# A hybrid attention and expert layer: late expert loads reordered, last pair in the common order, residual loads issued earlier

### What does this kernel compute?

```
h2 = x * (1 + scale2) + shift2                      # 512 tokens x 1024, float32
# group top-1 of 4, then expert top-2 of 8 in that group -> combine[token, expert]
for g in range(N_GROUPS):                           # 32 experts in all
    hid = silu(einsum('td,edf->tef', h, w_gate[g])) * einsum('td,edf->tef', h, w_up[g])
    y = y + einsum('tef,te,efd->td', hid, combine[:, g], w_down[g])
x = layer_norm(ALPHA * x + gate2 * y, ln2_g, ln2_b)
```

### What does the change do?

From the ninth expert on, SyncE issues the gate and up loads of an expert ahead of the down load of an earlier one: three experts behind at first, one behind from expert 23 on. The special order of the last pair is taken out on ScalarE, VectorE and TensorE. The residual loads `x1_back` wait for the four matmuls of `norm_rows` instead of `gates(30)`.

```diff
--- before.py
+++ after.py
@@ -470,14 +470,15 @@
             for i in (2, 3):
                 sp.wait_ge(st_x1[i], 16)
             load_gu_part(GU_RING - 1, 1)
-            for n in range(GU_RING, NE - 2):
+            load_gu(GU_RING)
+            dn_next = DN_RING
+            for n in range(GU_RING + 1, NE):
                 load_gu(n)
-                load_dn(n - GU_RING + DN_RING)
-            load_dn(NE - 4)
-            load_dn(NE - 3)
-            for n in (NE - 2, NE - 1):
-                load_gu(n)
-                load_dn(n)
+                behind = 3 if n < 22 else 2 if n == 22 else 1
+                while dn_next <= n - behind:
+                    load_dn(dn_next)
+                    dn_next += 1
+            load_dn(NE - 1)
 
 
             sp.wait_ge(flag_ready, 1)
@@ -495,7 +496,7 @@
                 sp.wait_ge(scattered[0], 16 * (NPAIR // Y_RING + NOVP))
 
 
-            sp.wait_ge(gu_done, NE - 1)
+            sp.wait_ge(n2_done, 4)
             for i in TAIL:
                 sp.dma_start(x1_back[:, i], x1_dram.rearrange("(i p) n -> i p n", p=P)[i]).then_inc(ld_x1[i], 16)
             for n in range(Y_RING):
@@ -818,10 +819,6 @@
                 silu(2 * j, 0)
                 if j == NPAIR - 3:
                     norm_rows()
-                if j == NPAIR - 1:
-                    hid_t(2 * j, 0)
-                    silu(2 * j + 1, 1)
-                    return
                 hid_t(2 * j, 0)
                 silu(2 * j + 1, 1)
                 if j + 1 < NPAIR:
@@ -1187,12 +1184,6 @@
                 ins.then_inc(y_ev, 1)
 
             def pair(j):
-                if j == NPAIR - 1:
-                    y_out(2 * j - 1, 1)
-                    hidden(2 * j, 0)
-                    y_out(2 * j, 0)
-                    hidden(2 * j + 1, 1)
-                    return
                 hidden(2 * j, 0)
                 if j > 0:
                     y_out(2 * j - 1, 1)
@@ -1583,15 +1574,6 @@
 
             def pair(j):
 
-                if j == NPAIR - 1:
-                    turn(2 * j - 1, 1)
-                    finish(2 * j - 1)
-                    pe.wait_ge(xe_ev, j + 1)
-                    gates(2 * j)
-                    turn(2 * j, 0)
-                    finish(2 * j)
-                    gates(2 * j + 1)
-                    return
                 if j > 0:
                     turn(2 * j - 1, 1)
                     pe.wait_ge(xe_ev, j + 1)
```

### Where does the old version spend its time?

How to read it: one execution, slowest core, us unless ns; L and a number is a source line. 1 busy time by engine, 2 the same in 40 slices (tenths; PEclk the granted TensorE clock), 3 DMA queues, 4 the chain that set the end, 5 groups by cost and what they waited for, 6 DMA issues and landing times.

```text
span 568.4 us, 6398 instructions
## 1 busy us (share of the span) xinstructions
PE 514.3 (90%) x2490; PEld 273.6 (48%) x2490; DVE 281.4 (50%) x514; ACT 100.4 (18%) x165; POOL 110.2 (19%) x114
## 2 busy tenths in 40 slices
PE   1999999999999999999972999999999778999892
PEld 1555468644445444445461555555555433545341
DVE  4466999655754673097478222223222121234287
ACT  1100211333132312010131211111121101221000
POOL 2000000153133310057412111111221101210015
PEclk9999999999999999999975899999999989989998
DMA  8999679933631182099389989999999999999863
GB/s 293 356 363 321 205 241 314 319 121 131 229 143 36 39 306 76 12 424 403 159 344 421 360 346 418 417 415 416 416 416 416 416 417 416 418 414 401 302 248 148
DMA packets 68687, 171.30 MB, mean 301 GB/s; under 512 B 7870, under 2 KB 43762, under 8 KB 60464
## 3 DMA queue, kind: packets, MB, share of 16 engines
q1 hardware_dynamic: 61424, 153.27, 71.0%
q10 hardware_dynamic: 2768, 9.49, 4.2%
q0 software_dynamic: 4464, 8.12, 3.8%
HBM read 160.65 MB, written 18.35 MB: 315 GB/s over the span
## 4 chain that ended last, share of the span: by engine, by line
PE 83%; DVE 7%; issue 3%; DMA 3%; ACT 1%; POOL 1%; SPq 0%; DVEq 0%; POOLq 0%; ACTq 0%
PE ps L1534 21%; PE ps L1408 11%; PE ps L1543 11%; PE ps L1455 10%; PE ps L1331 8%; PE ps L1378 5%; PE ps L1525 3%; PE ps L1371 2%; PE ps L1397 2%; DMA xg<-h_dram,slot_tok 2%; PE ps L1552 2%; PE ps L1473 2%; DMA xs<-in_x_dram 1%; DVE acc_rows L887 1%; PE ps L1651 1%
## 5 line engine op out<-in xcount | busy, mean ns | idle before, releaser
L1534 PE MATMUL ps<-w_gu,xT 128*64 128x256 f32 x1024 | 120.3, 389 | 0.0
L1534 PEld LDWEIGHTS ps<-w_gu,xT 128*64 128x64 f32 x1024 | 72.1, 140 | 39.3 <-issue 3.8
L1408 PE MATMUL ps<-hT,w_stage 128*128 128x512 f32 x192 | 84.8, 595 | 0.0
L1184 DVE TENSOR_TENSOR ysb<-ps,rows_gate 64x512 f32<-64x512 f32 x64 | 44.1, 689 | 76.4 <-PE ps L1543 75.9
L1543 PE MATMUL ps<-w_dn,hidT 128*64 128x512 f32 x256 | 64.4, 624 | 11.3 <-issue 10.2
L887 DVE SCALAR_TENSOR_TENSOR acc_rows<-ada_stage,csil,acc_rows 128x256 f32<-128x256 f32 x112 | 55.3, 493 | 4.0
L1455 PE MATMUL ps<-wo,mixT 128*128 128x512 f32 x128 | 55.6, 592 | 0.0
L1408 PEld LDWEIGHTS ps<-hT,w_stage 128*128 128x128 f32 x192 | 35.5, 190 | 41.0 <-issue 41.0
L1175 DVE TENSOR_TENSOR hid<-ps,silu_sb 128x128 f32<-128x128 f32 x32 | 9.3, 292 | 89.8 <-ACT silu_sb L803 89.8
L1331 PE MATMUL ps<-hT,w_first 128*128 128x512 f32 x96 | 45.2, 619 | 0.9 <-DVE hT L913 0.9
L592 POOL DMA_INDIRECT y_dram<-ysb,slot_row x15 | 15.2, 1011 | 154.4 <-DVE ysb L1184 154.4
(11 more groups left out here) (205 smaller groups left out, 505.0 us busy)
## 6 DMA issues: line engine op xcount, KB each, us to landing
w_gu<-in_w_gate_dram SPq DMA_DIRECT2D x32, 1024.0 KB, 18.6
w_gu<-in_w_up_dram SPq DMA_DIRECT2D x32, 1024.0 KB, 23.6
w_dn<-in_w_down_dram SPq DMA_DIRECT2D x32, 1024.0 KB, 23.9
ada_stage<-in_w_ada_dram SPq DMA_DIRECT2D x16, 1024.0 KB, 6.7
w_stage<-in_w_in_dram SPq DMA_DIRECT2D x9, 1024.0 KB, 8.3
ada_in<-in_w_ada_dram SPq DMA_DIRECT2D x16, 512.0 KB, 9.8
y_dram<-zeros ACTq DMA_DIRECT2D x4, 1024.0 KB, 5.9
wo<-in_w_out_dram SPq DMA_DIRECT2D x1, 4096.0 KB, 14.2
```

The costliest lines, as they stand in the source:

```text
L1184: ins = w.tensor_tensor(to[e * HD:(e + 1) * HD, b * 512:(b + 1) * 512], ps[b * HD:(b + 1) * HD, 6 + e, :], gate2r[b * HD:(b + 1) * HD, b * ...
L1408: ins = t.matmul(ps[:, 6], st[:, k, (f % 2) * P:(f % 2 + 1) * P], hT[:, k], start=k == 0, stop=k == KC - 1)
L1534: ins = t.matmul(ps[a * SLOTS:(a + 1) * SLOTS, 2 + e, 0:2 * P], rows_in[:, k, e * SLOTS:(e + 1) * SLOTS], weights[:, :, k, a * P:(a + 1) * ...
```

### How long did it take before?

| | us |
|---|---|
| median of 3 runs (lowest, highest) | 569.94 (569.28, 570.7) |
| profiled execution, its own time | 570.33 |
| span of its trace | 568.4 |
| PE busy in the span | 514.3 (90%) |
| DVE busy | 281.4 (50%) |
| DMA, mean rate over the span | 301 GB/s |

### Did it help?

| | before | after |
|---|---|---|
| median of 21 runs (lowest, highest), us | 570.98 (569.27, 573.34) | 568.60 (567.5, 570.31) |
| profiled execution, its own time, us | 570.33 | 567.5 |
| span of its trace, us | 568.4 | 565.7 |

A forecast was written before the change was run, and what follows sets the result against it. The prediction took weight loads to bound the expert stage from 341 us. About 4 us gained (2.2 from loads, up to 2.2 from the gap), less 1 for y_tok and 0.5 for clock, left 2.5: 567.4 us, range 564.0 to 570.6.

The forecast's parts named there:

- Loads bound the stage, and the order alone buys nothing back, because the bytes stay: Expert stage from 341 us: DMA engines full (share 1.02), so correcting the load order alone does not recover TensorE's stalls (4.18 us in one place).
- Early refills bring the last landing some 2.2 us forward, near 533.1: Between 320 and 341 us: refills stop queueing behind a down buffer in use, recovering about 2.3 us of idle transfer time.
- The common pair order closes the gap between the last landing and the last down matmul, up to 2.2 us: Last expert pair: common order hides exposed waits of 0.70 and 0.35 us, so the last down matmul starts close behind its landing.
- Minus 0.5 us for a lower clock: TensorE after stalls: 0.5 us taken off, as the down group after the 4.18 us stall took 2.78 us, the last 1.94.
- Minus 1 us for late y_tok loads: Tail: the second-last pair's scatter and the y_tok loads fall later against the end; 1 us off, residual loads making up part.
- The way to the other side: Stalls right ahead of the tail drop the clock and y_tok lands late: costs 6 us against 4 gained; slower, chance 0.11.
- The sum: Whole kernel: about 4 us gained at the experts' end, less 1 and 0.5 us, leaves 2.5 us, so 567.4 us.

### Why the prediction came out right, and which steps of it did not

The main cause of the gain of 2.4 us (570.98 to 568.60, ratio 0.996, 0.9948 to 0.9973) is that the last weights land earlier and that the last pair now asks for them in the order in which they land. The up weights of expert 31 landed 208.4 us after the end of the first expert's gates, against 212.0 where only the pair order was changed. Three parts make this up, and they pay only together: early refills, a new order of the late loads, and the common order of the last pair. With all loads changed and the old pair order the kernel took 572.12 us (1.0024, 1.0007 to 1.0041), with the new pair order and the old loads 572.58 us (1.0028, 1.0007 to 1.0048): each is slower than before. Both orders without the early refills took 570.74 us (0.9986, 0.9968 to 1.0004) and the early refills alone 570.02 us (0.9988, 0.9975 to 1.0001): neither can be told from the kernel before (570.68 and 570.69 beside them).

Point by point:

- **Loads bound the stage, and the order alone buys nothing back, because the bytes stay.** Half right. With the old pair order the changed loads even cost 1.4 us: that order asked for the down weights of expert 29 first, which now came later, and TensorE stood for 3.23 us. But with the common pair order the new order of the late loads did buy time, 570.74 us without any early refill against 572.58 us with the old loads (the residual loads were issued earlier too, which by itself changed nothing measurable). The bytes ahead of the very last load stay; the up load of expert 31, which has more work behind it, moved one transfer ahead and landed 2.5 us sooner.
- **Early refills bring the last landing some 2.2 us forward, near 533.1.** The mechanism was right. The DMA share between 320 and 341 us rose from 0.89 to 0.99, and the last down load landed at 532.7 instead of 535.3. Since the execution after entered the stage 1.5 us earlier anyway, 1.2 of these are the change's in this pair of traces, counted from the end of the first gates (the gate and up matmuls of the first expert, ahead of any reordered load); with the early refills alone it was 2.1 us, counted the same way. The count is rough: with only the pair order changed, and so the same loads as before, it came out 0.6 us sooner as well.
- **The common pair order closes the gap between the last landing and the last down matmul, up to 2.2 us.** In the measured kernel this step failed. The gap was 537.54 - 535.3 = 2.2 us and is 534.83 - 532.7 = 2.1 us. The forecast took the last down load for the one that sets the end. After the change the chain runs through the up load of expert 31, which landed at 527.10: TensorE idles for 2.43 us until then, and two down groups follow behind it. Most of what is left of the gap is the clock of the next point: with those gates at 3.67 us, the last down matmul would by estimate have begun near 533.1, 0.4 us behind the landing. Where the gates did take 3.67 us, in the change without early refills, the gap was 1.1 us.
- **Minus 0.5 us for a lower clock.** The term was right in kind and too small. The gates of expert 31 took 5.36 us right after that stall, against 3.62 before, so 1.7 us went there. The granted clock was 1.00 between 515 and 525 us, and 0.75 between 525 and 530, where it was 0.50 from 528.5 on, within the gates (columns as in the stretches of the trace after):

```profile
525.00:530.00 5.00, 2.86 (x16) 1.70 (x18) 0.87 (x2) 0.01 (x1) 0.97 (x1) 0.75 0.91 370
528.50:530.00 1.50, 1.50 (x10) 0.87 (x8) 0.00 (x0) 0.00 (x0) 0.00 (x0) 0.50 0.88 355
```

The Trainium skill ("TensorE: Matmul & The Clock Gate", Part 1) says that the array runs at one of two levels, 1.2 or 2.4 GHz, and at the lower when idle. The trace agrees on the two levels: 528.5 to 530 stands at 0.50 and 515 to 525 at 1.00, and 0.75 is a mean over both. Idle time is not the only thing that goes before a fall here, as the last section shows.
- **Minus 1 us for late y_tok loads.** These loads, which read the scattered rows back, did fall later against the end, issued 5.1 us ahead of the first matmul on the last pair's rows where it was 6.0, but this cost nothing: from that matmul on the tail took 27.42 us before and 27.44 after. The danger was real, though. In the change without early refills these loads were issued only 2.1 us ahead, the scatter and then the read-back of its rows set the end, and the tail took 28.8 us. In the measured kernel the longer stall (2.43 us against 1.11) and the slower gates (5.36 us against 3.67) gave those transfers 3.0 us more.
- **The way to the other side: the clock drops right ahead of the tail and y_tok lands late, 572 us.** The first half came true, for 1.7 us; the second cost nothing.
- **The sum.** 2.5 us was forecast and 2.4 measured, but not by these terms, so the close hit is partly luck. (The 567.4 us started from 569.94, the median of three runs; 21 runs gave 570.98.) In the two traces the loads gave 1.2 us instead of 2.2 and the gap 0.1 instead of 2.2, with the 1.7 us of the slower clock already in it; nothing went to y_tok. That is 1.3 us, which fits the 1.2 us that the traces differ by from the end of the first gates to the last pair's rows. The other half of the 2.4 us is in the medians only, and no trace here places it.

The third part of the diff, residual loads issued behind the weights, did nothing that can be measured: with them late again the kernel took 569.00 us (0.9972, 0.9956 to 0.9988). What stays open is how much each part is worth, since the worth of one hangs on the others: the early refills gave 0.7 us alone, which is not clear of noise, and 1.7 to 2.1 us on top of both orders (570.74 to 569.00 and 568.60).

### What carries over to other kernels?

Where a queue of loads and its consumer are both near the limit, change the order of the loads and the order of the asking together, and judge each against the other: here the changed loads and the changed pair order each lost over 1 us alone, and together they won 2.4. Ask for each of the last loads, not only for the very last, when it lands and how much work is left behind it; here not the very last load but an earlier one, with more work behind it, held up the end. An idle stretch of the transfer engines early in a bound stage is worth having back, but here its worth was clear (1.7 us or more) only where what followed could use earlier data; alone it gave 0.7 us, not clear of noise.

### What did the runs show of the hardware?

At the gates of expert 31 the clock fell after a stall of 2.43 us (gates 5.36 us) and not after one of 1.11 us (3.67 us, in the change without early refills), one execution each. The length of the stall alone does not decide it: in the trace after, the down group behind a stall of 3.54 us took its usual 1.94 us (at 433.55), and the one behind a stall of 3.02 us took 3.68 (at 449.89). The clock also fell without any idle time that the profile shows. In the trace after, between 480 and 500 us, TensorE is busy throughout and the granted clock is 0.91 (columns as in the stretches above); the matmuls that spread one row over 128 partitions come there, and the down group right behind them took 3.26 us where it usually takes 1.94. In all seven traces the down group behind these matmuls took 3.26 to 3.68 us; that they are the cause was not tested:

```profile
480.00:500.00 20.00, 20.00 (x122) 9.54 (x120) 4.34 (x9) 4.44 (x10) 3.40 (x4) 0.91 1.02 414
```

```profile
490.06 4.11 PE L1572 MATMUL ps<-norm,ones_back 1*128 1x512 f32 x8
494.09 3.26 PE L1534 MATMUL ps<-w_dn,hidT 128*64 128x512 f32 x8
```

The loads of one queue landed in the order of their issue, some 24 us behind it: the up load of expert 31 at 527.1, the down loads of experts 30 and 31 at 529.5 (505.14 + 24.4) and 532.7. So one place in the program order was worth a transfer: 1 MiB at the 416 GB/s of this stage is 2.5 us, the 2.5 us seen. The Trainium skill ("DMA: Bandwidth & Descriptors", "Queues, rings and completion order") says that each of the DMA engines consumes a queue's descriptors in ring order, though completion across engines is not promised to follow it; the landings here agree.
